# Grouped-query attention of a two-layer block on one Trainium2 core: values split into two parts and held stationary, turned probabilities streaming

**Trace summary.** How to read it: one execution, slowest core, us unless ns; L and a number is a source line. 1 busy time by engine, 2 the same in 40 slices (tenths; PEclk the granted TensorE clock), 3 DMA queues, 4 the chain that set the end, 5 groups by cost and what they waited for, 6 DMA issues and landing times.

```text
span 3200.4 us, 43004 instructions
## 1 busy us (share of the span) xinstructions
PE 3131.4 (98%) x15821; PEld 2601.3 (81%) x15821; DVE 1969.8 (62%) x2773; ACT 1258.4 (39%) x1920; POOL 177.8 (6%) x176
## 2 busy tenths in 40 slices
PE   8999999899999999999999999999999999999999
PEld 6888877678888888886788888989888887878887
DVE  6764557866755676457765554897555465565543
ACT  3222323752222422236642233765334354453332
POOL 1000011100000000000120000332000001000000
PEclk9999999999999999999999999999999999999999
DMA  6543342025532454332145433554332220123332
GB/s 182 169 139 102 107 123 66 1 78 159 164 116 94 126 169 145 99 98 66 52 137 168 135 102 106 165 153 144 92 104 93 91 98 7 33 73 97 100 100 71
DMA packets 388599, 346.11 MB, mean 108 GB/s; under 512 B 12512, under 2 KB 340637, under 8 KB 388477
## 3 DMA queue, kind: packets, MB, share of 16 engines
q1 hardware_dynamic: 388477, 344.49, 35.8%
HBM read 338.22 MB, written 2.10 MB: 106 GB/s over the span
## 4 chain that ended last, share of the span: by engine, by line
PE 87%; DVE 8%; ACT 3%; issue 1%; SPq 1%; DMA 0%; POOL 0%; ACTq 0%; DVEq 0%; POOLq 0%
PE ps L1045 26%; PE ps L1047 26%; PE ps L1046 26%; DVE w_lo L1929 2%; PE ps L1135 1%; ACT scores_even L2061 1%; PE ps L1193 1%; PE ps L1208 1%; PE ps L1228 1%; SPq L936 1%; PE ps L1124 1%; DVE scores_even L2773 0%; PE ps L1787 0%; PE ps L1788 0%; PE ps L1786 0%
## 5 line engine op out<-in xcount | busy, mean ns | idle before, releaser
L1045 PE MATMUL ps<-a_hi,w_hi 128*128 128x512 f32 (+1 forms) x2920 | 1106.0, 379 | 23.7 <-DVE w_lo L1929 8.4
L1046 PE MATMUL ps<-a_lo,w_hi 128*128 128x512 f32 (+1 forms) x2920 | 1098.9, 376 | 0.0
L1047 PE MATMUL ps<-a_hi,w_lo 128*128 128x512 f32 (+1 forms) x2920 | 1098.4, 376 | 0.0
L1929 DVE TENSOR_TENSOR w_lo<-w_raw,w_hi 128x1024 fp32r<-128x1024 f32 (+1 forms) x526 | 642.1, 1244 | 178.9 <-ACT w_hi L1909 176.1
L1909 ACT ACTIVATE w_hi<-w_raw 128x1024 fp32r<-128x1024 f32 (+1 forms) x526 | 543.6, 1046 | 362.6 <-PE ps L1047 302.4
L1045 PEld LDWEIGHTS ps<-a_hi,w_hi 128*128 128x128 f32 x2920 | 551.9, 189 | 129.1 <-issue 20.4
L1046 PEld LDWEIGHTS ps<-a_lo,w_hi 128*128 128x128 f32 x2920 | 552.2, 189 | 101.1 <-issue 2.0
L1047 PEld LDWEIGHTS ps<-a_hi,w_lo 128*128 128x128 f32 x2920 | 551.9, 189 | 100.6
L1045 PE MATMUL ps<-hs_hi,w_hi 128*128 128x512 f32 x1008 | 392.7, 390 | 1.0 <-DVE hs_lo L3274 1.0
L1047 PE MATMUL ps<-hs_hi,w_lo 128*128 128x512 f32 x1008 | 392.2, 389 | 0.0
L1046 PE MATMUL ps<-hs_lo,w_hi 128*128 128x512 f32 x1008 | 392.2, 389 | 0.0
(11 more groups left out here) (394 smaller groups left out, 3105.2 us busy)
## 6 DMA issues: line engine op xcount, KB each, us to landing
w_raw<-in_ffn_w_up SPq DMA_DIRECT2D x220, 512.0 KB, 4.7
w_raw<-in_ffn_w_down SPq DMA_DIRECT2D x154, 512.0 KB, 3.5
ada_raw<-in_ada_w SPq DMA_DIRECT2D x96, 512.0 KB, 3.9
w_raw<-in_ffn_w_gate SPq DMA_DIRECT2D x88, 512.0 KB, 4.9
w_raw<-in_ev_w_in SPq DMA_DIRECT2D x20, 512.0 KB, 4.4
w_raw<-in_attn_w_qkv SPq DMA_DIRECT2D x12, 512.0 KB, 3.9
w_raw<-in_mla_w_out SPq DMA_DIRECT2D x8, 512.0 KB, 3.6
w_raw<-in_attn_w_o SPq DMA_DIRECT2D x8, 512.0 KB, 3.5
```

Of the source, the lines that this page charges most:

```text
L1045: mm(dst, hi, rhi, start=start, stop=False)
L1046: mm(dst, hi, rlo, start=False, stop=False)
L1047: return mm(dst, lo, rhi, start=False, stop=stop)
L1929: nc.vector.tensor_tensor(w_lo[:, s, 0:width], w_raw[:, s, 0:width], w_hi[:, s, 0:width].bitcast(F32), ALU.subtract).then_inc(lo_made.sem, 1)
```

**Starting point.**

| what | value |
|---|---|
| median of three runs | 3199.8 us |
| the profiled execution's own time | 3202.26 us |
| its span | 3200.4 us |
| TensorE busy | 3131.4 us (98%) |
| VectorE busy | 1969.8 us (62%) |
| ScalarE busy | 1258.4 us (39%) |
| GpSimd busy | 177.8 us (6%) |
| mean granted TensorE clock | 0.991 |

**Computes.**

```python
def _gqa(q, k, v):
    s = jnp.einsum('bqkgd,bskd->bkgqs', q, k).astype(jnp.float32) * (ATTN_HEAD_DIM ** -0.5)
    p = jax.nn.softmax(s, axis=-1).astype(v.dtype)
    return jnp.einsum('bkgqs,bskd->bqkgd', p, v)
```

**Change tried.**

- Values are split too: `v_att` becomes `v_att_hi` (ScalarE's copy out of PSUM, as before) and `v_att_lo` (a new VectorE subtraction, `value_rests`). TensorE now waits for the rests (`vl_s`) ahead of `project(2)` and `project(3)`.
- Attention goes by key blocks j = 0 to 5 of a head: four transposes bring one key block of all 512 queries into a bank, ScalarE copies it to `pT_att_hi`, VectorE subtracts to `pT_att_lo`, and `three` multiplies with the values stationary and 512 queries streaming in `fp32r`. The output has features on the partitions, so no transposes are needed behind it.
- The inverse row sums are spread over the partitions by four transposes a head (`inverse_rows`, j = 6), copied by ScalarE (`rows_taken`) and multiplied in by VectorE (`scaled`). The head's output is split by ScalarE (`out_hi`) and GpSimd (`out_lo`).
- A head's first turn needs all four chunks of its probabilities. The scores of the next head are spread over j = 0 to 3; for head 0 two chunks are made before the work `beside` it and two behind.
- GpSimd subtracts the rests of queries 3 to 7 and of the second key group (`later`).
- `project_out` starts straight behind the last products, in banks that come free first.

Core of the diff, tile declarations and the removal of the old code left out:

```diff
+        v_att_hi = arena("v_att_hi", [P, 6, 2 * P], F32R, 22528)
+        v_att_lo = arena("v_att_lo", [P, 6, 2 * P], F32R, 32768)
...
+                def bank_free(u, j):
+                    before = 7 * u + j - 2
+                    if before >= 0:
+                        u0, j0 = divmod(before, 7)
+                        if j0 < 6:
+                            pe.wait_ge(ptd_s.sem, at.ptd0 + 6 * u0 + j0 + 1)
                         else:
+                            pe.wait_ge(pta_s.sem, at.pta0 + 7 * u0 + 7)
                 def turn_(u, j):
+                    if j == 0:
+                        pe.wait_ge(p_s.sem, at.p0 + 4 * u + 4)
+                    bank_free(u, j)
+                    for c in range(4):
+                        last = nc.tensor.transpose(ps[:, bank(u, j), c * P:(c + 1) * P],
+                                                   sm_att[:, u % 2, 768 * c + j * P:768 * c + (j + 1) * P], ident[:, :])
                     last.then_inc(t_s.sem, 1)
+                def inverse_rows(u):
+                    pe.wait_ge(rl_s.sem, at.rl0 + u + 1)
+                    bank_free(u, 6)
+                    spread_rows(bank(u, 6), stats[:, 6 + u % 2, :]).then_inc(t_s.sem, 1)
                 def values(u, j):
+                    pe.wait_ge(ptd_s.sem, at.ptd0 + 6 * u + j + 1)
                     if j == 0 and u >= 2:
                         pe.wait_ge(o_s.sem, at.o0 + u - 1)
+                    slot = (6 * u + j) % 2
+                    three(ps[:, 6 + u % 2, :], *at.heads[u]["v"](j), pT_att_hi[:, slot, :], pT_att_lo[:, slot, :], j == 0, j == 5)\
+                        .then_inc(pv_s.sem, 1)
+                scores(0, 0)
+                scores(0, 1)
+                beside()
+                scores(0, 2)
+                scores(0, 3)
                 for u in range(at.units):
+                    for j in range(7):
+                        if j < 6:
+                            turn_(u, j)
+                        else:
+                            inverse_rows(u)
+                        if j < 4 and u + 1 < at.units:
+                            scores(u + 1, j)
+                        if j:
+                            values(u, j - 1)
...
-                    pe.wait_ge(vt_s.sem, ph.vt0 + 2)
+                    pe.wait_ge(vl_s.sem, ph.vl0 + 2)
                     project(2, b + 4, w_used, a_lo_s, ph.lat.al0, SEQ, {1: (lambda: key_sums(1), key_swaps),
...
-                    pe.wait_ge(vt_s.sem, ph.vt0 + 4)
+                    pe.wait_ge(vl_s.sem, ph.vl0 + 4)
...
-                    pe.wait_ge(o_s.sem, ph.att.o0 + 8)
-                    project_out(ph, o_att, b + 12)
+                    project_out(ph, b + 12, (4, 5, 6, 7, 0, 1, 2, 3))
...
                 for u in range(at.units):
+                    for j in range(6):
+                        turned_hi(u, j)
+                        if 1 <= j <= 4 and u + 1 < at.units:
                             exps(u + 1, j - 1)
+                        if j == 2 and u:
+                            out_hi(u - 1)
+                        if j == 4 and u < len(at.later):
+                            if u != 1:
+                                act.wait_ge(nrm_s.sem, at.nrm0 + 6 + max(0, u - 1))
+                            qk_hi(at.later[u])
+                    rows_taken(u)
+                out_hi(at.units - 1)
...
+                maxima(0, 0)
+                maxima(0, 1)
+                beside()
+                maxima(0, 2)
+                maxima(0, 3)
                 for u in range(at.units):
+                    inverse(u)
+                    for j in range(6):
+                        turned_lo(u, j)
+                        if j < 4 and u + 1 < at.units:
                             maxima(u + 1, j)
+                        if j == 1 and u:
+                            scaled(u - 1)
+                        if j == 2 and u < 4:
+                            roped(u)
+                scaled(at.units - 1)
...
+                    def value_rests(g, bank0):
+                        T, kb = (CTX, SEQ)[g], (4, 0)[g]
+                        for i in range(2):
+                            dve.wait_ge(vt_s.sem, ph.vt0 + 2 * g + i + 1)
+                            at = (slice(None), slice(kb, kb + T // P), slice(i * P, (i + 1) * P))
+                            v.tensor_tensor(v_att_lo[at], ps[:, bank0 + i, 0:T].rearrange("p (c f) -> p c f", f=P),
+                                            v_att_hi[at].bitcast(F32), ALU.subtract).then_inc(vl_s.sem, 1)
...
                     split_lo(dve, b + 6)
                     split_lo(dve, b + 7)
+                    value_rests(0, 2)
                     values(1)
...
                     split_lo(dve, b + 10)
+                    value_rests(1, 4)
                     split_lo(dve, b + 11)
...
+                    for u in range(ph.att.units):
+                        if u:
+                            out_lo(u - 1)
+                        if u < len(ph.att.later):
+                            src, hi, lo = ph.att.later[u]
+                            pool.wait_ge(qk_hi_s.sem, ph.qk0 + len(ph.first_splits) + u + 1)
+                            g.tensor_tensor(lo, src, hi.bitcast(F32), ALU.subtract).then_inc(qk_lo_s.sem, 1)
+                    out_lo(ph.att.units - 1)
```

More of the change, by code:

```diff
@@ L1085, in late_turns, with attention, bank @@
                     to_features(ctx_tok, 2, k, 5 + turn % 3)
[L1087 to L1092, removed]
+            def attention(at, beside):
+                def bank(u, j):
+                    return 4 + (7 * u + j) % 2
@@ L1094, in scores @@
                 def scores(u, c):
                     head = at.heads[u]
-                    if c == 0 and head["need"] is not None:
+                    if c == 0:
                         pe.wait_ge(qk_lo_s.sem, head["need"])
[L1098 to L1103, removed]
@@ L1113, in scores @@
-                    last.then_inc(s_s.sem, 1)
+                    if 4 * u + c >= 2:
+                        pe.wait_ge(sm_s.sem, at.sm0 + 4 * u + c - 1)
+                    q = [t[:, c * P:(c + 1) * P] for t in head["q"]]
+                    for first, end, to in ((0, 512, 2 * (c % 2)), (512, 768, 2 * (c % 2) + 1)):
+                        k = [t[:, first:end] for t in head["k"]]
+                        last = three(ps[:, to, 0:end - first], q[0], q[1], k[0], k[1], True, True)
+                    last.then_inc(s_s.sem, 1)
@@ L1128, in values @@
                 def values(u, j):
-                    c, kbs = units_t[j]
-                    made, first = ((ptd_s, at.ptd0), (pta_s, at.pta0))[j % 2]
-                    pe.wait_ge(made.sem, first + per_t // 2 * u + j // 2 + 1)
+                    pe.wait_ge(ptd_s.sem, at.ptd0 + 6 * u + j + 1)
                     if j == 0 and u >= 2:
                         pe.wait_ge(o_s.sem, at.o0 + u - 1)
-                    for i, kb in enumerate(kbs):
-                        last = mm(ps[:, 6 + u % 2, c * D:(c + 1) * D], wk.pT[:, j % 2, i * P:(i + 1) * P],
-                                  at.heads[u]["v"](kb), start=(kb == 0), stop=(kb == (5 if full else c)))
@@ L1137, in values @@
-                    last.then_inc(pv_s.sem, 1)
-                if full:
-                    steps = [(u, c) for u in range(at.units) for c in range(4)]
-                    scores(0, 0)
-                    scores(0, 1)
-                    if beside is not None:
-                        beside()
-                    for t, (u, c) in enumerate(steps):
-                        turn_(u, 2 * c)
-                        turn_(u, 2 * c + 1)
-                        if t + 2 < len(steps):
-                            scores(*steps[t + 2])
-                        values(u, 2 * c)
-                        values(u, 2 * c + 1)
-                    return
```

239 lines of the change are left out of this document (72 added, 167 removed).

**After the run.** New time over old: 1.0037, so close to no change.

The changed kernel takes 3215.1 us (median of 6 runs, 3212.7 to 3215.9) where the kernel before takes 3201.1 in the same session (6 runs, 3199.6 to 3206.1): a ratio of 1.0037, with a 95% interval of 1.0027 to 1.0047. It is slower, by 0.4%. The prediction had said 3210.0. The profiled execution has a span of 3213.5 us against 3200.4, so 13.1 us are to be found.

What follows compares the result with a forecast made beforehand. TensorE was taken to bound the attention; attention and start +2.3, GpSimd +1.1, value rests +3.4 and +1.8, clock +1.5 made +10.1 on 3199.8, so 3210.0 us. Bounds were 3207.3 and 3212.5, the range 3203.5 to 3216.

Steps and rivals of the forecast that it cites:

- TensorE's work: In the attention: the new order's work sums to 90.7 us, 12 less than now; a head without waits 11.6.
- Rival (E): Attention products dearer, 48 x 0.09 us for going over: 4.3 us more, 3214; counted in the forecast's 78%.
- The chain: Attention's turn, copy, rest and product in series, 2.03 us: waits of 8.4 (heads 0 to 5), 0.8 and 2.2.
- Rival (B): Copy and rest of an attention block under 1.5 us, heads lose nothing: 3198, or 3193 and faster; 3% for each.
- The start: Ahead of the attention's first turn, which needs four chunks of probabilities: TensorE waits 2.9 us.
- The collision: In heads 1 to 3, GpSimd's output rest holds VectorE's query rotation: +1.1 us, bounds 0 and 2.2.
- The rests of the values: Ahead of the third and fourth projections, value rests stand behind weight rests on VectorE: +3.4 and +1.8 us.
- Rival (C): Heads as forecast, but the rests of the values ahead of the projections hidden: 3203, no change to speak of; 10%.
- The clock: Behind the longest of the new TensorE pauses, one fall to half the clock: +1.5 us, bounds 0 and 3.0.
- Rival (D): In the attention, the clock falls in every head: 12 us more, 3222; 6%.

Runs made afterwards that it cites:

- kernel with six edits: The kernel with five edits, with the rotation in slot 0 and the third query's copy behind the first head's exponentials: 3187.5 us, ratio to before 0.9959.
- kernel with five edits: Changed kernel with value rests early, sixth copy ahead of exponential, rotation in slot 3, first head's scores first, products two turns late: 3190.9 us, 0.9964 to before.

**Why the prediction was right, and where it was off.**

- **TensorE's work.** A head without waits measures 11.45 us in the kernel with six edits; the prediction had 11.6. Over the eight heads that is some 1 us too much. Rival (E) falls: the products are not dearer. Its price was too high as well: of the 48 groupings that it charged with 0.09 us, 27 stood in the sum already, so it would have added 1.9, not 4.3.
- **The chain.** 0.5 ahead of block 4 and 0.9 ahead of block 5: measured 0.53 and 0.77. Heads of 13.0: measured 12.79 with the rotation out of the way, so 12.79 - 11.45 = 1.34 of waits where 1.4 was said. Head 6: 12.31 - 11.45 = 0.86 for 0.8. The last: 9.56 us to the output product, where its 28 transposes, 18 matmuls, six goings-over and 2.2 us of waits add up to 9.55. That block 5 waits for ScalarE's list is shown by moving the exponential and the copy of the later query, which took that wait away. Rival (B) falls with it.
- **The start.** 2.9 said, 2.72 measured.
- **GpSimd.** The collision came at nearly its full price: 1.92 for three heads where 1.1 was taken as a toss between 0 and 2.2. GpSimd was first in all three. That its rests otherwise cost nothing is shown by taking them back to VectorE. The Trainium skill, "GPSIMD Engine Reference", section "1. Specifications", says that GpSimd shares its SBUF interfaces with VectorE and contends with VectorE instructions that have two SBUF inputs. The traces agree: the rotation, both operands in SBUF, is the one that is held, 1.77 us against 0.69.
- **The rests of the values.** 3.4 and 1.8 said, 3.34 and 1.77 measured, and gone when the rests are moved. Rival (C) falls.
- **The clock: the step that failed.** "I take one fall, behind the longest, +1.5." The size of one was right, 1.70 in the third projection; the number was not. A second one stands behind the start's pause (head 0 takes 14.25 against 12.79, 1.46 more), and the sums and swaps between them lost 2.29 where an earlier stretch gave 1.58 back. In all 3.9 in place of 1.5, and more than the bound of 3.0 for two falls. The row on which the second had been excluded, a pause of 2.70 us without a fall, does not carry: the pause of 2.72 ahead of the first turn came with a fall, and in the changed kernel so did the very pause of that row, ahead of the first scores (2667.03; at 0.51 from 2668.10). That the sums run into a longer stretch stood in no term. What decides whether such a stretch comes is open.
- **Rival (D)**, a fall in every head, did not come: from head 1 to head 6 the granted clock is 1.00 although TensorE stops twice in each. The Trainium skill, "TensorE: Matmul & The Clock Gate", section "A second HAM failure mode: psum-queue depth-cycling", tells of a kernel in which short stops made the clock swing; stops of 0.3 to 1.0 us did not do so here.

```profile
2703.20:2781.70 78.50, 72.86 (x421) 59.37 (x420) 54.94 (x99) 53.26 (x101) 14.69 (x11) 1.00 0.00 1
```

The sum of 10.1 becomes 13.1 by +2.4 for the clock, +0.8 for the collision, -1.0 for TensorE's work, -0.2 for the start, and 0.8 that lies ahead of the second projection's end (0.51) and behind the output product (0.33), where the changed part does not reach; the remaining 0.2 is rounding and the scores, 2.38 for 2.26.

That the time lies in the range is in part luck. The sum's own upper bound, with two falls and the full collision, was 3212.5; 3215.1 lies 2.6 above it (1.3 of that because the kernel before took 3201.1 here and not 3199.8) and is inside only through the room left for (E), which did not come. The direction and the waits of the chain, the start and the values' rests came out by the mechanisms named.

**What to carry to other kernels.**

Where an engine works through a list, a new item is as late as the item in front of it: look for the earliest point at which its inputs are there, and what the list does before. A gain on the busiest engine is kept only if every step that feeds it has enough other work beside it, and most such causes can be priced from one trace, but two cures can collide, so the combination has to be read again. A pause of TensorE can cost more than itself: count a stretch at the lower clock behind it too, also for pauses that were harmless elsewhere, and treat its size as open where traces of the same code differ.

**What the runs showed of the hardware beyond that.**

- After the pause of 3.17 to 3.18 us the granted clock was 0.50 for about 3.4 us in all seven traces that have it, and in none of the five without it. At the pause of 2.5 to 2.8 us ahead of the first turn it fell in all eight traces, between 0.64 us ahead of the restart and 0.40 behind it; with 1.35 and 0.83 us in that place in none of three (in the kernel before the place is another). After the 2.70 us ahead of the first scores the full clock held into the sums in seven traces of twelve; in four of the other five it fell 1.2 to 1.3 us behind the restart, in one 0.64 ahead of it. The length of a pause alone does not say what follows.
- The 16 sums of queries (128 x 1 products, 32 records) took 3.63 us at the full clock, 4.40 in the kernel before, and 6.96 at half the clock.
- VectorE's rotation is held for as long as GpSimd still works, not by a fixed amount. It ended 0.54 us after GpSimd in head 2 of the changed kernel (2725.16 and 2724.62) and 0.55 after it in head 1 of the kernel with five edits (2699.05 and 2698.50), whether that made it 1.77 or 1.66 us long.
